# Transformer block on eight cores: each core's 256 own tokens taken as two sets of 128 tokens 1024 apart

## What was changed

Each core takes two sets of 128 tokens, 1024 positions apart, in place of 256 contiguous ones. Each set has its own halo of 2 and its own reach of 16, so there are 260 queries and 292 columns of own input where there were 258 and 274. For a key tile the columns computed begin at the first query of the first set that can see it: 260 for the tiles 0 to 7, 258 for tile 8, 130 for tiles 9 to 15 and 128 for tile 16, where before there were 258 for tiles 0 to 14, 256 for tile 15 and 128 for tile 16. The causal mask is added in four tiles (7, 8, 15, 16) where it was added in three (14, 15, 16). Own raw tokens and their squares get an area of their own, in the place of the ring of split inputs that is filled later, so the first block of raw input no longer waits for them; the block's split now waits until they are read. The matrix that spreads the sums (`halves`) is set by GpSimd during the attention and not by VectorE at the start. Operations on own tokens that leave out the halos address two stretches per row, as do the loads and stores of own tokens.

```diff
@@ -42,11 +42,17 @@
 NEG = -1e30
 SCALE = float(HD) ** -0.5
 
+SETS = 2
+APART = SEQ // SETS
 OWN = SEQ // CORES
+SET = OWN // SETS
 HALO = 2
-QN = OWN + HALO
+QS = SET + HALO
+QN = SETS * QS
 REACH = 16
-UN = QN + REACH
+US = QS + REACH
+UN = SETS * US
+REST = QN - 2 * P
 RING = META + 4 * P
 BLOCKS = (TILES - 1) // 2
 VH = AW // 2 + HEADS // 2
...
@@ -173,9 +179,32 @@
 OWN_PARTS = [(0, KT // 2), (KT // 2, KT)]
 
 
+def first_frame(s):
+
+    return L - (SETS - 1 - s) * APART - QS
+
+
 def first_query(n):
 
-    return max(0, frames(n)[0] - (L - QN))
+    key = frames(n)[0]
+    for s in range(SETS):
+        if key < first_frame(s) + QS:
+            return s * QS + max(0, key - first_frame(s))
+
+
+def masked(n):
+
+    key = frames(n)[0]
+    for s in range(SETS):
+        q = key - first_frame(s)
+        if -P < q < QS:
+            return s * QS + max(0, q), max(0, -q), P - max(0, -q)
+    return None
+
+
+def by_set(view, first=0):
+
+    return view.rearrange("p (s c) -> p s c", s=SETS)[:, :, first:]
 
 
 class Pair:
...
@@ -266,19 +294,20 @@
                         [[sb(f"cv{w}{s}", [P, OWN], F32, at) for s in range(2)] for w in range(2)]))
         raw = raw + raw_first + raw_late
 
-        xT, (prob, o_sb, sums, cat32, dd, run_second) = region(
+        xT, (prob, o_sb, sums, cat32, dd, run_second, halves), (own_raw, own_sq) = region(
             2 * KT * RING * 4,
             lambda at: pair("xT", [P, KT, RING], at),
             lambda at: ([sb(f"prob{s}", [P, QN], F32, at) for s in range(PROBS)], sb("o_sb", [P, QN], F32, at),
                         sb("sums", [P, QN], F32, at),
                         sb("cat32", [P, KT, QN], F32, at), pair("dd", [P, GROUPS, QN], at),
-                        [sb(f"run_second{e}", [P, QN], F32, at) for e in range(2)]))
+                        [sb(f"run_second{e}", [P, QN], F32, at) for e in range(2)], sb("halves", [P, P], F32, at)),
+            lambda at: (sb("own_raw", [P, KT, UN], F32, at), sb("own_sq", [P, KT, UN], F32, at)))
         run = [[run_first[:, e, :] for e in range(2)], run_second]
         sqf = cat32[:, :, 0:OWN]
 
         (x_raw, x_sq), (Q1, Q2), (x_own, hid) = region(
-            2 * KT * UN * 4,
-            lambda at: (sb("x_raw", [P, KT, UN], F32, at), sb("x_sq", [P, KT, UN], F32, at)),
+            2 * KT * (META + 2 * P) * 4,
+            lambda at: (sb("x_raw", [P, KT, META + 2 * P], F32, at), sb("x_sq", [P, KT, META + 2 * P], F32, at)),
             lambda at: (sb("Q1", [P, HEADS, QN], F32R, at), sb("Q2", [P, HEADS, QN], F32R, at)),
             lambda at: (sb("x_own", [P, KT, QN], F32, at), [pair(f"hid{s}", [P, OWN], at) for s in range(2)]))
         top = fe[:, 0, 0:4]
...
@@ -404,13 +437,15 @@
 
             def load_x_own(part):
                 k0, k1 = OWN_PARTS[part]
-                sp.dma_start(x_raw[:, k0:k1, :], i_["x_own"][:, k0:k1, :]).then_inc(x_own_landed[part], 16)
+                sp.dma_start(own_raw[:, k0:k1, :], i_["x_own"][:, k0:k1, :]).then_inc(x_own_landed[part], 16)
 
             def load_x(b):
                 n = block_cols(b)[1]
 
-                sp.wait_ge(xlo_done, KT * (b + 1))
-                sp.wait_ge(sq_done, b + 1)
+                if b:
+
+                    sp.wait_ge(xlo_done, KT * (b + 1))
+                    sp.wait_ge(sq_done, b + 1)
                 sp.dma_start(x_raw[:, :, 0:n], i_["x0"] if b == 0 else i_["xb"][b - 1]).then_inc(x_landed, 16)
 
             def copy_keys(h):
...
@@ -448,7 +483,9 @@
                 load_weights(i)
 
             sp.wait_ge(score_done, ALL_S)
-            sp.dma_start(x_own[:, :, :], i_["x_own"][:, :, REACH:UN]).then_inc(own_landed, 16)
+            for s in range(SETS):
+                sp.dma_start(x_own[:, :, s * QS:(s + 1) * QS], i_["x_own"][:, :, s * US + REACH:(s + 1) * US]) \
+                    .then_inc(own_landed, 16)
             for i in range(LATE + LATE_RAW, len(STREAM)):
                 load_weights(i)
             for m in STORE_ORDER:
...
@@ -456,7 +493,8 @@
                     sp.wait_ge(y_normed_last, 1)
                 else:
                     sp.wait_ge(y_normed, m + 1)
-                sp.dma_start(out[:, 2 * m:2 * m + 2, :], h2[:, 2 * m:2 * m + 2, HALO:QN]).then_inc(y_stored[m], 16)
+                sp.dma_start(out[:, 2 * m:2 * m + 2, :].rearrange("p k (s c) -> p k s c", s=SETS), own_frames(slice(2 * m, 2 * m + 2))) \
+                    .then_inc(y_stored[m], 16)
             for m in range(KT // 2):
                 sp.wait_ge(y_stored[m], 16)
 
...
@@ -508,31 +546,33 @@
 
             def windows(g):
 
-                u, now, width_now, k = u32[:, g, :], u32[:, g, :], 1, 0
+                sums_of = [by_set(w[:, :]) for w in wsum]
+                u, width_now, k = by_set(u32[:, g, :]), 1, 0
+                now = u
                 while width_now < WINDOWS[g]:
                     first = 2 * width_now - 1
-                    then(nc.gpsimd.tensor_tensor(wsum[k % 2][:, first:UN], now[:, first:UN],
-                                                 now[:, first - width_now:UN - width_now], ALU.add))
-                    now, width_now, k = wsum[k % 2], 2 * width_now, k + 1
-                mean = wsum[k % 2]
-                then(nc.gpsimd.tensor_scalar(mean[:, REACH + 1:UN], now[:, REACH + 1:UN], 1.0 / WINDOWS[g], None,
+                    then(nc.gpsimd.tensor_tensor(sums_of[k % 2][:, :, first:US], now[:, :, first:US],
+                                                 now[:, :, first - width_now:US - width_now], ALU.add))
+                    now, width_now, k = sums_of[k % 2], 2 * width_now, k + 1
+                mean = sums_of[k % 2]
+                then(nc.gpsimd.tensor_scalar(mean[:, :, REACH + 1:US], now[:, :, REACH + 1:US], 1.0 / WINDOWS[g], None,
                                              ALU.mult))
 
-                then(nc.gpsimd.tensor_tensor(mean[:, REACH:REACH + 1], now[:, REACH:REACH + 1], const("inv_halo", g),
-                                             ALU.mult))
-                nc.gpsimd.tensor_tensor(u[:, REACH:UN], mean[:, REACH:UN], u[:, REACH:UN], ALU.subtract) \
+                halo = const("inv_halo")[:, SETS * g:SETS * (g + 1)].rearrange("p (s c) -> p s c", c=1)
+                then(nc.gpsimd.tensor_tensor(mean[:, :, REACH:REACH + 1], now[:, :, REACH:REACH + 1], halo, ALU.mult))
+                nc.gpsimd.tensor_tensor(u[:, :, REACH:US], mean[:, :, REACH:US], u[:, :, REACH:US], ALU.subtract) \
                     .then_inc(d_done, 1)
                 pool.wait_ge(d_done, g + 1)
 
             pool.wait_ge(proj_out, OWN_UNITS)
             windows(0)
             windows(1)
-            add_squares(block_cols(2)[1], 3)
+            add_squares(x_sq, block_cols(2)[1], 3)
             windows(2)
             windows(3)
             nc.gpsimd.memset(V32[:, WSUM_TILE:TILES, :, HD:VD], 1.0).then_inc(v_ones_set, 1)
             for b in range(3, BLOCKS):
-                add_squares(block_cols(b)[1], b + 1)
+                add_squares(x_sq, block_cols(b)[1], b + 1)
 
             pool.wait_ge(stats_done, BLOCKS + 1)
             pool.wait_ge(xlo_done, KT * (BLOCKS + 1))
...
@@ -560,13 +600,17 @@
             key_lo(0)
             pool.wait_ge(proj_out, PROJ_UNITS)
             nc.gpsimd.memset(sums[:, :], 1.0).then_inc(sums_set, 1)
-            pool.wait_ge(sums_set, 1)
+            nc.gpsimd.memset(halves[:, :], 0.0).then_inc(sums_set, 1)
+            pool.wait_ge(sums_set, 2)
+            for e in range(2):
+                nc.gpsimd.memset(halves[64 + 32 * e:65 + 32 * e, e * HD:(e + 1) * HD], 1.0).then_inc(sums_set, 1)
+            pool.wait_ge(sums_set, 4)
             key_lo(1)
             key_lo(2)
             for g in range(GROUPS):
                 pool.wait_ge(dhi_done, g + 1)
-                nc.gpsimd.tensor_tensor(dd.lo[:, g, :], u32[:, g, REACH:UN], dd.hi[:, g, :].bitcast(F32),
-                                        ALU.subtract).then_inc(dlo_done, 1)
+                nc.gpsimd.tensor_tensor(by_set(dd.lo[:, g, :]), by_set(u32[:, g, :], REACH),
+                                        by_set(dd.hi[:, g, :].bitcast(F32)), ALU.subtract).then_inc(dlo_done, 1)
             pool.wait_ge(dlo_done, GROUPS)
             for h in range(3, HEADS):
                 key_lo(h)
...
@@ -611,17 +655,21 @@
             def own_hi(part):
                 act.wait_ge(x_own_landed[part], 16)
                 for k in range(*OWN_PARTS[part]):
-                    nc.scalar.activation(own.hi[:, k, :], x_raw[:, k, :], ACT.Copy, scale=const("g1", k)) \
+                    nc.scalar.activation(own.hi[:, k, :], own_raw[:, k, :], ACT.Copy, scale=const("g1", k)) \
                         .then_inc(xhi_done, 1)
 
             def block_squares(b):
                 act.wait_ge(x_landed, 16 * (b + 1))
-                squares(block_cols(b)[1], b + 1)
+                squares(x_sq, x_raw, block_cols(b)[1], b + 1)
 
             def x_hi(b):
 
                 ring, n, _ = xs(b)
```

(91 more changed lines are left out.)

## The computation

```python
def rmsnorm(x, g):
    return x * lax.rsqrt(jnp.mean(x * x, axis=-1, keepdims=True) + EPS) * g

def reference(...):
    h = jnp.concatenate([meta, x], axis=1)                   # (1, 2064, 1024)
    z = rmsnorm(h, norm1_g) @ w_in                           # q, k, v: 512 each; f: 8; u: 512
    # forgetting attention, 8 heads of 64:
    #   F = cumsum(log_sigmoid(f)); logit[t,s] = q_t.k_s/8 + F[t] - F[s], s <= t; softmax; @ v
    a = forgetting_attention(q, k, v, f_logit)
    # pool: 4 groups of 128 channels, mean over the last 2, 4, 8, 16 frames minus the frame, mapped and scaled
    p = multiscale_pool(u, w_pool, pool_scale)
    h = h + jnp.concatenate([a, p], axis=-1) @ w_out
    up = causal_dwconv(rmsnorm(h, norm2_g) @ w_up, conv_w, conv_b)   # 3 taps over positions
    gate, val = up[..., :2688], up[..., 2688:]
    h = h + (silu(gate) * val) @ w_down
    return rmsnorm(h, normf_g)[:, 16:]
```

## Where the time went without the edit

| | us |
|---|---|
| median of three runs | 604.96 |
| the profiled execution | 604.74, span of its slowest core 602.9 |
| spans of the eight cores | 599.3 to 602.9 |
| start until 58 us, TensorE busy | 42.4 |
| 58 to 245.6 us (keys, values), TensorE busy | 183.5 of 187.6 |
| 245.6 to 370 us (the eight heads), TensorE busy | 118.5 of 124.4 |
| 403 to 585 us (MLP), TensorE busy | 179.3 of 182 |
| 585 to 603 us (end), TensorE busy | 8.4 of 18 |

### Profiler output for the unedited kernel

The page is one execution under the profiler, slowest core; times in us unless marked ns, Lnnn a source line. Parts: engine busy times, 40 slices in busy tenths (PEclk is TensorE's granted clock), DMA queues, the critical chain, the costliest instruction groups (busy, mean ns, idle before and its releaser), DMA issues.

```text
span 602.9 us, 10926 instructions; the slowest of 8 cores (599.3 to 602.9 us)
## 1 busy us (share of the span) xinstructions
PE 561.0 (93%) x4302; PEld 537.7 (89%) x4302; DVE 397.1 (66%) x728; ACT 290.7 (48%) x545; POOL 120.5 (20%) x87
## 2 busy tenths in 40 slices
PE   3889899999999999999998999969999999999983
PEld 2879899999999899888787888969999999999982
DVE  4897532432333627777868674777788988888875
ACT  6655234143142473478676667553344344444424
POOL 0434563120220422334525120000000000000002
PEclk9999899999999999999999999979999999999988
DMA  8944202202202011111310062564456556556502
GB/s 248 290 126 125 70 2 71 71 1 71 71 1 89 1 36 35 37 36 37 106 37 18 19 176 73 174 179 139 137 159 192 177 178 192 188 178 183 164 1 70
DMA packets 24242, 62.64 MB, mean 104 GB/s; under 512 B 1792, under 2 KB 12160, under 8 KB 23680
## 3 DMA queue, kind: packets, MB, share of 16 engines
q1 hardware_dynamic: 24192, 61.95, 34.4%
HBM read 56.67 MB, written 1.05 MB: 96 GB/s over the span
## 4 chain that ended last, share of the span: by engine, by line
PE 50%; DVE 24%; issue 7%; ACT 6%; POOL 2%; DVEq 0%; ACTq 0%; POOLq 0%
PE bank L1175 15%; PE bank L1244 15%; PE bank L1327 9%; DVE cv L1126 7%; DVE slot_k_lo L825 5%; DVE slot_v_lo L825 4%; DVE cv L1123 3%; PE bank L1317 3%; PE bank L1276 2%; PE bank L1318 2%; ACT slot_v_hi L603 2%; ACT slot_k_hi L603 2%; POOL x_sq L478 2%; DVE cv L1148 1%; DVE up L1115 1%
## 5 line engine op out<-in xcount | busy, mean ns | idle before, releaser
L674 ACT ACTIVATE prob<-bank,gate 128x258 f32<-128x258 f32 (+2 forms) x136 | 62.2, 468 | 44.3 <-PE bank L1318 31.2
L1327 PE MATMUL bank<-prob,V 128*65 128x258 f32 (+2 forms) x272 | 79.1, 374 | 1.7 <-ACT sums L687 1.7
L1244 PE MATMUL bank<-WV_hi,xT_hi 128*128 128x260 f32 x272 | 79.1, 291 | 1.3 <-POOL WV_lo L469 1.3
L1244 PE MATMUL bank<-WV_hi,xT_lo 128*128 128x260 f32 x272 | 77.7, 286 | 0.0
L1244 PE MATMUL bank<-WV_lo,xT_hi 128*128 128x260 f32 x272 | 77.5, 285 | 0.0
L1175 PE MATMUL bank<-xT_hi,WK_hi 128*128 128x256 f32 (+1 forms) x256 | 72.8, 284 | 0.0
L1175 PE MATMUL bank<-xT_lo,WK_hi 128*128 128x256 f32 (+1 forms) x256 | 72.3, 282 | 0.0
L1175 PE MATMUL bank<-xT_hi,WK_lo 128*128 128x256 f32 (+1 forms) x256 | 72.0, 281 | 0.0
L478 POOL TENSOR_TENSOR x_sq<-x_sq 128x1024 f32<-128x1024 f32 (+8 forms) x27 | 41.9, 1552 | 119.4 <-ACT x_sq L609 118.0
L1175 PE MATMUL bank<-xg_hi,slot_k_hi 128*128 128x258 f32 x176 | 51.7, 294 | 2.3 <-DVE h L1096 2.3
L1244 PEld LDWEIGHTS bank<-WV_hi,xT_hi 128*128 128x128 f32 x272 | 51.9, 191 | 1.7 <-POOL WV_lo L469 1.5
(11 more groups left out here) (205 smaller groups left out, 1709.5 us busy)
## 6 DMA issues: line engine op xcount, KB each, us to landing
raw_late<-in_w_gate SPq DMA_DIRECT2D x21, 512.0 KB, 3.6
raw_late<-in_w_value SPq DMA_DIRECT2D x21, 512.0 KB, 4.1
raw_late<-in_w_down SPq DMA_DIRECT2D x21, 512.0 KB, 3.7
x_raw<-in_xb SPq DMA_DIRECT2D x7, 1024.0 KB, 6.7
K<-K SPq DMA_DIRECT2D x8, 516.0 KB, 4.2
raw_late<-in_w_out SPq DMA_DIRECT2D x5, 512.0 KB, 7.6
raw_first<-in_w_v SPq DMA_DIRECT2D x3, 520.0 KB, 5.4
raw_first<-in_w_q SPq DMA_DIRECT2D x3, 512.0 KB, 11.5
```

Of the source, the lines that this page charges most:

```text
L674: nc.scalar.activation(prob[s % PROBS][:, c0:QN], score_ps[s % 3][:, c0:QN], ACT.Exp, scale=SCALE, bias=gate[:, n, h:h + 1]).then_inc(exp_ ...
L1244: mm = nc.tensor.matmul(v_ps[v % 4][:, 0:VH], xT.part(a)[:, k, f0:f0 + P], WV.part(c)[:, w0:w0 + VH], start=k == 0 and y == 0, stop=k == K ...
L1327: nc.tensor.matmul(o_ps[h % 2][0:VD, c0:QN], V32[:, n, h, :], prob[s % PROBS][:, c0:QN], start=n == 0, stop=True, skip_group_check=True).t ...
```

## On the chip

Run time went down by 0.53%.

The changed kernel takes 601.45 us (median of 12 runs), 0.9947 of the kernel before (95% interval 0.9936 to 0.9959): 3.2 us less of 605. Some executions of either kernel run with the cores of one die, or of both, at a lower granted clock and take some per cent longer; medians and ratios in this document leave them out. The profiled execution took 603.6 us, its slowest core a span of 601.8 us.

The account below looks back on a forecast made before the run. TensorE's order of work, with one VectorE chain per head, was taken to set the attention's pace. A gain of 7.5 us there less 2.3 us of costs gave 5 us less: 599.8 us, range 594.5 to 603.5.

Parts of the forecast that it names:

- Prices of the narrow products: TensorE in attention: narrow tile saves 0.22 us in value products, some 0.08 us in scores and maxima; 14 us if TensorE-bound.
- The chain takes back what the tail saves: Merge of maxima to next head's first score: 4.1 us, dependent steps stay 258 wide, last five tiles' saving becomes waiting.
- What remains per head: Attention: two narrow tiles before the merge, smaller VectorE backlog; some 0.7 us for seven heads, 1.8 us last; 7.5 us total.
- an extra product gave slack: Attention heads with an extra product: about 1 us saved there, where other heads save some 0.7 us.
- The costs: New columns in MLP, output and own projections, larger first load, shorter stretches in last store: 2.3 us against the gain.
- The way to slower: Chain at the head's end and ScalarE's copies take back all attention gain, costs leave 607 us; slower given 0.08.
- The input block that no longer waits: Input loads: the block freed from waiting gains nothing, as weight slots set the pace of the loads there.

## Looking back

### Why the prediction was right, and where its sum was off

The forecast was 599.8 us, 5 us less, with a range of 594.5 to 603.5 us; measured were 601.45 us against 605 us. The direction and the mechanism held; the gain in the attention was forecast too large.

**The main cause.** Half-wide key tiles save TensorE 11.4 us in the attention, net of the added mask products, and a chain that does not get shorter hides most of it. Without the step that carries the maxima into the next head's queries, the eight heads take 114.0 us in the kernel before and 102.6 us in the changed one; with it, 124.0 and 119.5 us. From the merge of the maxima to the next head's first score pass 4.0 us after the change and 4.1 us before it. Before, TensorE filled that time with wide tiles (0.67 us each); now narrow ones (0.39 us) leave it waiting: 5.0 us in all for the diagonal, the small matrix that VectorE builds from the merged maxima for the spreading product, where it waited 1.9 us before. The last head has no such chain behind it and alone gives 2.1 of the 4.4 us (14.7 to 12.5 us).

**Prices of the narrow products: right one by one, too large in sum.** A value product at half width was to save 0.22 us, a score product 0.06 us when its weights are in place and 0.01 us otherwise. The chain of waits after the change shows 0.22 us for both halves of a value product where it was 0.43 us, and 0.06 and 0.11 us for the two score products, where wide ones take 0.12 us each (the forecast had read this from projection products of the same width). The second of two 130-column products ends 0.11 us after the first, although the first ends 0.06 us after the value product ahead of it. By the Trainium skill, page "TensorE: Matmul & The Clock Gate", section "Back-to-back issue gap", the spacing in a stream of weight loads and matmuls is set by both; the trace agrees, as half the columns bring the second product only from 0.12 to 0.11 us. Added up, these prices had given 14 us if TensorE alone set the pace of the heads; without the step that carries the maxima 11.4 us were measured, 2.1 us of it in the last head and 1.2 to 1.4 us in each other. Why these seven gave less than the 1.8 us forecast was not looked into.

**The chain takes back what the tail saves: right.** The tail is the last tiles of a head, behind the transposes of the merged maxima; the forecast was that the steps across VectorE and TensorE there, about 4 us, do not get shorter. From the transposes to the next head pass 3.9 to 4.0 us in heads 0, 1 and 6 of both kernels and 4.7 us in heads 3 and 5, which have one more product there. Heads 2 and 4, where GpSimd stretches the chain, take 5.3 and 4.9 us before and 4.9 and 4.8 us after (with the clock at full speed).

**What remains per head: wrong, the step that failed.** I had put 0.7 us a head for two narrow tiles ahead of the merge, and 1 us where an extra product gave slack. The narrow scores and maxima ahead of the transposes saved next to nothing, net of the added mask products: in head 1 TensorE takes 7.5 us from tile 3 to tile 12, and before the change it took 7.6. The value product of a tile is issued three tiles after its score, so none of the narrow ones runs ahead of the transposes at tile 12. Five of the seven fall into the chain and are hidden; only those of tiles 14 and 15, issued during the first three tiles of the next head, save on the path. That is what the heads show: 0.6 to 0.8 us in heads 1, 2, 3 and 5 where the clock stayed up (in head 1 the first three tiles take 2.2 us in place of 2.7), but 0.3 us in head 6 and 0.1 us in head 4, where TensorE then waits for ScalarE's copy of the sums until nearly the same moment as before, and 0.3 us in head 0, which has no head before it whose narrow value products it could issue. And where one more product (the spreading of the sums) stands before the next head, it waits for the same one-row writes, so there was no slack to gain. With the clock at full speed the eight heads give 5.5 us (124.0 to 118.5), not the 7.5 us of the forecast; with it as measured they give 4.4 us.

**A clock that falls: not forecast.** In head 2 TensorE waits 1.4 us for the diagonal. Before the change it waited 1.1 us there, and the clock stayed up on all eight cores. After it, five cores fell to half, from 2.4 to 1.2 GHz, behind that wait for some 3 us, and a sixth fell in head 4. This costs 1.1 us in the mean of the cores and up to 2.4 us on one. With GpSimd's subtractions of four output weights replaced by memsets, which shortened the wait, no core fell and the heads took 115.0 us on all. The time is that of the slowest core, so such falls count whichever core they hit. The Trainium skill, page "TensorE: Matmul & The Clock Gate", section "What's actually happening", gives an idle state of 1.2 GHz and a busy state of 2.4 GHz; the granted 0.50 and 1.00 agree.

**The costs: about right.** The new columns outside the heads, a larger first load and a store in shorter stretches were put at 2.3 us; the means of the cores grew by 0.6 us before the heads and by 1.1 us behind them. The 0.6 us is not resolved: the kernel before and the same kernel without the step that carries the maxima, alike up to the heads, reached them after 247.2 and 245.7 us. The change with all tiles left at their old width took 609.0 us, 4.3 us more than the kernel before, of which 2.2 us in the heads are mask products and two more queries; masks had been put at 0.3 us a head. The input block that no longer waits gained nothing, as forecast: on the slowest core its load was issued at 16.1 us, at 16.5 us before, and the next weight load at 20.4 us, at 20.1 us before.

**The way to slower: not met,** but near in kind. The forecast's way to 607 us was that the chain and ScalarE's copies take back all of the attention's gain. With the maxima packed into nine tiles and the transposes two tiles earlier the kernel took 603.8 us, no better than before the change: in head 1 VectorE's series of 17 maxima starts later behind ScalarE's keys and completes the merge when it did before, elsewhere TensorE's own products fill the time behind the merge (4.3 us), and in heads 2 and 4 the chain meets GpSimd's subtractions.

### What to carry to other kernels

Less work for the busiest engine is worth what lies outside of chains that cross engines: find the chain that runs from one stage into the next, measure it end to end, and count as gain only what stands ahead of it or behind the last one. Where a pipeline delays one operation by some steps, work out in which step the cheaper instances are really issued. Before thinning TensorE's work beside such a chain, look for what stretches the chain itself; here the overlap with four GpSimd instructions cost 3.2 us of head time before the change and 4.5 us after it, as much as the change brought in the heads.

### What the hardware showed that was not expected

- A VectorE instruction with two SBUF operands (128x256, 0.42 us) took 1.27 to 1.65 us when it began while GpSimd subtracted two SBUF operands, and the merge of maxima 1.74 us in head 4 (0.43 us alone). A smaller one, 128x4 with a scalar per partition, took 2.30 us beside such a subtraction and 0.22 us alone. The Trainium skill, page "SBUF — State Buffer", section "SBUF: two separate sides", says that a VectorE instruction with two SBUF inputs and a GpSimd instruction that reads SBUF share a pair of ports, which the first of them holds for its whole length while the other waits. The trace agrees: in the kernel before the diagonal of head 2 began at 288.65 us and ended 0.28 us after GpSimd's subtraction (290.30 and 290.02 us).
- The granted clock fell to half behind a wait of 1.4 us on five of eight cores, at the same place of the same program, and on none behind the 1.1 us of the kernel before. The length of the one wait does not decide it alone: with the maxima packed and the chain started earlier TensorE stood still for 3.0 us in head 4 on all eight cores, and on three of them the granted clock stayed at 1.00. What in the stretch of work decides it was not isolated.
